# A hybrid decoder step: two-head prompt steps, chunked top-k, norms by halves, 32-column decode blocks, pages within the value stage

### What is the reference?

```python
x = layer_norm(ALPHA * x + 0.5 * swiglu(x, ffn1_wi, ffn1_wo))        # norm 0
qa, ka, va, qb, kb, vb, qi, ki, wi = project(x, w_in)                 # ki has a small norm of its own
# prompt: mixer A, causal dilated windows (128,1), (512,4), (2048,16); mixer B, the 128 best keys
# decode: mixer A reads the cached K/V rows of those windows; mixer B reads pages, the 256 best of 2052 keys
s = relu(einsum('bthd,bsd->bths', qi, ki_all)); score = einsum('bths,bth->bts', s, wi)
_, idx = lax.top_k(score, k_sel)
o = concat(o_A, o_B)                                                  # both with a relative-position bias
x = layer_norm(ALPHA * x + o @ w_out)                                 # norm 1
x = layer_norm(ALPHA * x + 0.5 * swiglu(x, ffn2_wi, ffn2_wo))         # norm 2
x = x + (p @ ple_proj) * sigmoid(x @ ple_gate)
```

### What does the change do?

- Prompt attention takes two heads of a block in one step (32 steps): their scores use the partitions 0 to 63 and 64 to 127, their value products are interleaved into the two halves of a bank; the normalisation moves from ScalarE to VectorE.
- The decode scores of the indexer lie in 128 rows (four chunks of 512 or 544 columns by 32 queries). Each chunk makes a sorted list of 256, the lists are merged for the limit, and the chosen ones are marked in a third pass; all of it runs in the key stage.
- The norms work by halves of the tokens; the mean of the first six chunks is taken early, GpSimd adds the residual ahead, and the last output chunk and the first two units of the next product go half by half.
- The decode scores and values of mixer A use blocks of 32 columns; value rows load into one ring of seven.
- Mixer B of the decode rows runs inside the value stage; the page tile has keys and values in separate halves, so a page row of 512 B is written in two pieces of 256 B.
- At the start, the bias table is written to DRAM from ScalarE's queue, and the weight loads no longer stand behind it.

```diff
-            sp.wait_ge(S["rev_in"], 1)
-            sp.dma_start(REV_DRAM, spread(REV[:], 1, REV_COPIES)).then_inc(S["rev_out"], 16)
-            load_stage("wi1", 1, UP_ITERS, copies=2, copy0=-2)
+            load_stage("wi1", 1, 3)
+            load_stage("wi1", 3, 7, copies=3, copy0=-9)
+            load_stage("wi1", 7, UP_ITERS, copies=2, copy0=-2)
...
+        KVP = sb("kv_b_pages", [128, 2, DEC_BATCH * PAGES, HD], at=h_at)
...
-            eng.dma_start(KVP[:, q, :], cache_b[bass.ds(page, 1), :, 0:2 * HD].rearrange("o p n -> (o p) n")
+            eng.dma_start(KVP[:, :, q, :], cache_b[bass.ds(page, 1), :, 0:2 * HD].rearrange("o p (s n) -> (o p) s n", s=2)
                           ).then_inc(kv_in[g // 4 + 4 * (q % 2)], 16)
...
+            def load_values(m):
+                slot = value_slot(m)
+                if m >= VALUE_RING:
+                    sp.wait_ge(S["va_used"], (m - VALUE_RING) // 2 + 1)
+                elif slot < KEY_RING:
+                    sp.wait_ge(S["ka_t"], 56 - (55 - slot) % KEY_RING)
...
+            def add_square(which, m):
+
+                n = 7 * which + m + 1
+                pool.wait_ge(S["squared"], n)
+                if m == 1:
+                    pool.wait_ge(S["mean_ps"], which + 1)
+                    first = square_slot(which, 0)
+                else:
+                    pool.wait_ge(S["sq_added"], 6 * (which // 2) + m - 1)
+                    first = SUM[:]
+                nc.gpsimd.tensor_tensor(SUM[:], first, square_slot(which, m), ALU.add).then_inc(S["sq_added"], 1)
...
+            def affine(which, h, k):
...
+                act.wait_ge(S["zed"], n)
+                g, b = LN[:, 2 * which, k:k + 1], LN[:, 2 * which + 1, k:k + 1]
+                nc.scalar.activation(half(Y, k, h), half(Y, k, h), ACT.Identity, bias=b, scale=g
+                                     ).then_inc(S["xn_done"], 1)
+                act.wait_ge(S["xn_done"], n)
+                nc.scalar.activation(half(XH, k, h), half(Y, k, h), ACT.Copy).then_inc(S["xh_ln"], 1)
...
-                    nc.scalar.activation(l, l, ACT.Copy, scale=SMALL[:, 40 + k % 4:41 + k % 4]).then_inc(S["probs_done"], 1)
...
+            def variance(which, h):
+
+                dve.wait_ge(S["stat_ps"], 2 * which + h + 1)
+                bank = BANK[6 + h]
+                mean, power = bank[:, HALF + QUARTER:HALF + 2 * QUARTER], bank[:, HALF:HALF + QUARTER]
+                own.done(v.tensor_copy(STAT[:, h, :], mean))
+                own.done(v.tensor_tensor(STAT[:, h, :], STAT[:, h, :], STAT[:, h, :], ALU.mult))
+                v.scalar_tensor_tensor(STAT[:, h, :], power, LN_EPS, STAT[:, h, :], ALU.add, ALU.subtract
+                                       ).then_inc(S["var_sb"], 1)
...
+            def normalise(m):
+
+                dve.wait_ge(S["exp_done"], 2 * m + 2)
+                c, nk = 38 + 2 * m % 6, 128 * (m % 4 + 1)
+                own.done(v.reciprocal(SMALL[:, c + 6:c + 8], SMALL[:, c:c + 2]))
+                for h2 in range(2):
+                    l = LP[(2 * m + h2) % 6][:, 0:nk]
+                    v.tensor_scalar_mul(l, l, SMALL[:, c + 6 + h2:c + 7 + h2]).then_inc(S["probs_done"], 1)
...
-                if n % 4 == 0:
-                    own.done(v.max(SMALL[0:32, 24:32], SC[:]))
-                elif n % 4 == 2:
-                    own.done(v.match_replace(SC[:], SMALL[0:32, 24:32], SC[:], TAKEN))
-                    dec_rounds += 1
...
+            def list_rounds(first, last):
+
+                if first == 0:
+                    own.done(v.tensor_copy(SCW[:], SC[:, 0:CHUNK_COLS]))
+                for r in range(first, last):
+                    top = TOP[:, 8 * r:8 * r + 8]
+                    own.done(v.max(top, SCW[:]))
+                    own.done(v.match_replace(SCW[:], top, SCW[:], TAKEN))
...
+            def mark_rounds(first, last):
+
+                for r in range(first, last):
+                    own.done(v.match_replace(SC[:], TOP[:, 8 * r:8 * r + 8], SC[:], PASSED))
...
-                while dec_rounds < TOPK_DEC // 8 - 4 * (3 - a):
-                    take_eight(SC[:], SMALL[0:32, 24:32])
-                    dec_rounds += 1
-                if a == 3:
-                    taken_to_mask(SC[:]).then_inc(S["topk_dec_done"], 1)
-                dve.wait_ge(S["ka_sc"], 14 * (a + 1))
+                if a == 0:
+                    list_rounds(0, 16)
+                elif a == 1:
+                    list_rounds(16, 32)
+                    merge_lists()
+                    left_per_chunk()
+                elif a == 2:
+                    mark_rounds(0, 32)
+                    v.tensor_scalar(SC[:], SC[:], PASSED_LIMIT, NEG, ALU.is_ge, ALU.mult).then_inc(S["topk_dec_done"], 1)
...
+            def last_chunk(which, high, low):
+
+                u0, parts, tiles = ((FIRST["wo1"] + 14, 2, UNIT_TILES), (FIRST["w_out"] + 7, 1, KD),
+                                    (FIRST["wo2"] + 14, 2, UNIT_TILES))[which]
+                pe.wait_ge(S["y_part"], PART * which + 6)
+                for h in range(2):
+                    for part in range(parts):
+                        if h == 0:
+                            pe.wait_ge(S["lo_ready"], u0 + part + 1)
+                        for t in range(tiles):
+                            k = tiles * part + t
+                            last = tile_half(BANK[2 + h], (u0 + part) % 2, t, half(high, k, h), half(low, k, h),
+                                             k == 0, k == tiles * parts - 1)
+                            if h == 1 and k == 5:
+                                stats(which, 0)
+                            if h == 1 and k == 13:
+                                spread_rstd(which, 0)
+                        if h == 1:
+                            last.then_inc(S["unit_used"], 1)
+                    if h == 0:
+                        last.then_inc(S["last_half"], 1)
+                if parts == 1:
+                    spread_rstd(which, 0)
+                    stats(which, 1)
+
+            def first_units(which):
+
+                u0 = FIRST[("w_in", "wi2", "gate")[which]]
+                mid = which == 1
+                pe.wait_ge(S["centred"], 7 * which + 7)
+                for h in range(2):
+                    for u in range(2):
+                        if h == 0:
+                            pe.wait_ge(S["lo_ready"], u0 + u + 1)
+                        if u == 1:
+                            pe.wait_ge(S["y_last"], 2 * which + h + 1)
+                        for k in range(KD):
+                            if u == 0:
+                                pe.wait_ge(*rest_done(which, h, k))
+                            last = tile_half(BANK[2 * u + h], (u0 + u) % 2, k, half(XH, k, h), half(XL, k, h),
+                                             k == 0, k == KD - 1)
+                            if h == 0 and u == 0 and k == 2 and not mid:
+                                stats(which, 1)
+                            if h == 0 and u == 0 and k == (3 if mid else 6):
+                                spread_rstd(which, 1)
+                        if which == 2 and h == 1:
+                            last = embed(u0, u)
+                        if h == 1:
+                            last.then_inc(S["unit_used"], 1)
+
...
-            def scores(n):
+            def scores(m):
+                for h2 in range(2):
+                    n = 2 * m + h2
+                    if m >= 2:
+                        pe.wait_ge(S["logits_done"], n - 3)
+                    lo = slice(64 * h2, 64 * h2 + 64)
+                    if q < HEADS_A // 2:
+                        keys = PROJ[lo, C_KA + q, 0:nk]
+                    else:
+                        keys = KB2[lo, 0:nk] if h2 else PROJ[lo, C_KV, 0:nk]
+                    mm(SCORE_BANK[n % 4][:, 0:nk], PROJ[lo, C_QA + q, 128 * i:128 * i + 128], keys,
+                       start=True, stop=True).then_inc(S["sc_ps"], 1)
+
...
+            def values(m):
+                q, i = m // 4, m % 4
+                if i == 0 and q >= 2:
                     pe.wait_ge(S["o_sb"], q - 1)
-                pe.wait_ge(S["pt_sb"], n + 1)
+                pe.wait_ge(S["pt_sb"], 2 * m + 2)
                 for j in range(i + 1):
-                    val = VP[:, j, 64 * h:64 * h + 64] if h < HEADS_A else VBT[:, j, HD:128]
-                    last = mm(BANK[4 + q % 2][base:base + 64, 128 * i:128 * i + 128], val,
-                              PTS[:, n % 2, 128 * j:128 * j + 128], start=j == 0, stop=j == i)
+                    for h2 in range(2):
+                        h = 2 * q + h2
+                        val = VP[:, j, 64 * h:64 * h + 64] if h < HEADS_A else VBT[:, j, HD:128]
+                        last = mm(BANK[4 + q % 2][64 * h2:64 * h2 + 64, 128 * i:128 * i + 128], val,
+                                  PTS[:, m % 2, h2, 128 * j:128 * j + 128], start=j == 0, stop=j == i)
+                last.then_inc(S["pv_done"], 2)
...
-                for c in range(6):
```

(168 more changed lines are left out.)

1145 lines of the change are left out of this document (658 added, 487 removed).

### What does the profiler show before the change?

The page is one execution under the profiler, slowest core; times in us unless marked ns, Lnnn a source line. Parts: engine busy times, 40 slices in busy tenths (PEclk is TensorE's granted clock), DMA queues, the critical chain, the costliest instruction groups (busy, mean ns, idle before and its releaser), DMA issues.

```text
span 1761.6 us, 29189 instructions
## 1 busy us (share of the span) xinstructions
PE 1634.5 (93%) x11295; PEld 1419.6 (81%) x11295; DVE 693.0 (39%) x1112; ACT 461.2 (26%) x836; POOL 574.3 (33%) x344
## 2 busy tenths in 40 slices
PE   6699999999598999999999999987799999999778
PEld 5699999999397789555578874467699999999668
DVE  4122212322712467565774743137512212233454
ACT  1122222111322332444553441002322222211231
POOL 4243344343432222000234112024444334343342
PEclk8899999999698999555899998999799999999879
DMA  5965556663235224200048735736065556765201
GB/s 165 248 221 195 198 194 246 228 229 118 90 85 169 73 74 138 84 18 19 26 141 261 214 115 164 237 124 207 21 212 193 195 192 216 271 208 176 73 21 62
DMA packets 94592, 269.42 MB, mean 153 GB/s; under 512 B 28097, under 2 KB 36546, under 8 KB 93992
## 3 DMA queue, kind: packets, MB, share of 16 engines
q1 hardware_dynamic: 90920, 259.86, 45.5%
q0 software_dynamic: 3584, 8.39, 1.8%
HBM read 259.58 MB, written 109.10 MB: 209 GB/s over the span
## 4 chain that ended last, share of the span: by engine, by line
PE 84%; DVE 6%; issue 4%; SPq 2%; POOL 1%; ACT 1%; DMA 1%; DVEq 0%; ACTq 0%; POOLq 0%
PE bank L1212 19%; PE bank L1216 19%; PE bank L1214 18%; PE bank L1611 5%; PE bank L1491 5%; PE bank L1467 3%; PE bank L1448 3%; PE bank L1505 3%; PE bank L1456 2%; DVE x_new L910 1%; PE bank L1292 1%; PE bank L1347 1%; POOL x_rest L506 1%; DMA w_raw<-in_w_w_in 1%; DVE y L903 1%
## 5 line engine op out<-in xcount | busy, mean ns | idle before, releaser
L496 POOL TENSOR_TENSOR w_rest<-w_raw,w_high 128x1024 fp32r<-128x1024 f32 (+2 forms) x162 | 424.4, 2620 | 790.1 <-ACT w_high L624 790.1
L1212 PE MATMUL bank<-x_high,w_high 128*128 128x272 f32 x1952 | 426.2, 300 | 59.2 <-POOL x_rest L506 44.8
L1216 PE MATMUL bank<-x_high,w_rest 128*128 128x272 f32 x1952 | 412.9, 294 | 0.0
L1214 PE MATMUL bank<-x_rest,w_high 128*128 128x272 f32 x1952 | 412.2, 293 | 0.0
L624 ACT ACTIVATE w_high<-w_raw 128x1024 fp32r<-128x1024 f32 (+2 forms) x162 | 183.9, 1136 | 859.4 <-PE bank L1216 755.6
L1212 PEld LDWEIGHTS bank<-x_high,w_high 128*128 128x128 f32 x1952 | 314.0, 194 | 86.5 <-issue 57.2
L1214 PEld LDWEIGHTS bank<-x_rest,w_high 128*128 128x128 f32 x1952 | 316.6, 194 | 0.0
L1216 PEld LDWEIGHTS bank<-x_high,w_rest 128*128 128x128 f32 x1952 | 314.3, 194 | 0.0
L856 DVE SCALAR_TENSOR_TENSOR hidden<-silu_gate,bank 128x272 f32<-128x272 f32 x88 | 34.5, 434 | 420.8 <-ACT silu_gate L642 420.8
L1216 PE MATMUL bank<-hidden_high,w_rest 128*128 128x272 f32 x704 | 145.7, 288 | 0.0
L1212 PE MATMUL bank<-hidden_high,w_high 128*128 128x272 f32 x704 | 145.5, 288 | 0.0
(11 more groups left out here) (226 smaller groups left out, 1822.7 us busy)
## 6 DMA issues: line engine op xcount, KB each, us to landing
out_a_sample<-in_cache_a SPq DMA_DIRECT2D x73, 1344.0 KB
w_raw<-in_w_wi SPq DMA_DIRECT2D x88, 512.0 KB, 5.0
cache_a_ring<-in_cache_a SPq DMA_DIRECT2D x88, 384.0 KB, 4.1
w_raw<-in_w_wo SPq DMA_DIRECT2D x32, 704.0 KB, 4.5
w_raw<-in_w_w_in SPq DMA_DIRECT2D x26, 512.0 KB, 3.5
values_a<-in_cache_a SPq DMA_DIRECT2D x24, 384.0 KB, 3.8
w_raw<-in_w_gate SPq DMA_DIRECT2D x8, 640.0 KB, 3.8
idx_pages_ring<-in_cache_b SPq DMA_DIRECT2D x128, 32.0 KB, 1.8
```

The source lines that it names most:

```text
L496: nc.gpsimd.tensor_tensor(WL[:, s, 0:tiles, :], RAW[:, slot, 0:tiles, :], WH[:, s, 0:tiles, :].bitcast(F32), ALU.subtract).then_inc(S["lo_ ...
L1212: mm(banks[n][:, 0:HALF], wh, xh[n], start=start, stop=False)
L1214: mm(banks[n][:, 0:HALF], wh, xl[n], start=False, stop=False)
L1216: last = mm(banks[n][:, 0:HALF], wl, xh[n], start=False, stop=stop)
```

### How long did it take before?

| | us |
|---|---|
| median of 3 runs | 1759.53 (1752.64 to 1762.9) |
| single runs | 1762.9, 1752.64, 1759.53 |
| span of the profiled execution | 1761.6 |
| TensorE matmul busy | 1634.5 (93%) |
| TensorE weight load busy | 1419.6 (81%) |
| VectorE busy | 693.0 (39%) |
| GpSimd busy | 574.3 (33%) |
| ScalarE busy | 461.2 (26%) |
| HBM read, written | 259.58 MB, 109.10 MB |

### Faster or slower?

The edit saved 14.2% of the run time.

The changed kernel takes 1505.37 us, the median of four runs (1503.59 to 1506.47), against 1756.09 us for the kernel before in the same job (four runs, 1739.07 to 1762.9). The ratio is 0.8584 with a 95% interval of 0.852 to 0.8648. The profiled execution took 1506.47 us, its span of 1504.8 us is 256.8 us shorter than the span before.

What follows compares the result with a forecast made beforehand. TensorE was taken to bound nearly every touched stage except the start and the norms. Savings of 15 + 65 + 75 + 5 + 50 = 210 us gave about 1550 us, range 1490 to 1612.

Steps and rivals of the forecast that it cites:

- Prompt attention: Prompt attention, 190 us before: pairing heads nearly halves score and value products, but not transposes; 115 us expected, 75 off.
- The top-k rounds leaving the stage: VectorE in prompt attention: it gains the normalisation and loses half of the top-k rounds; no separate saving given.
- Norms: Three norms, windows of some 43 us: statistics under the last chunk, next units on half of x; 22 off each, 65 in all.
- Start: Start, 26 us of TensorE idle in 65: weight loads freed from the bias table; 15 us off.
- Keys: Key stage, 131 us with 106 us of transfers: 256 B pieces add, round operations of 0.6 us fit under; 5 us off.
- Mixer B and the values: Mixer B and values, 133 us together: TensorE's part falls below 67 us of value transfers; 83 for both, 50 off.
- The rival of the forecast: Whole kernel: rounds stay 2.3 us, paired heads don't overlap, smaller pieces eat the 50; 1,770 us; chance of slower 0.03.

### Why was the prediction right, and where its terms were off?

The forecast was 1550 us with a range of 1490 to 1612; the kernel took 1505.4. The direction and the mechanisms that it named held, but it had no price for the clock of TensorE, and the sum of the savings was 210 us where the traces show 257. The main cause of the shorter time is prompt attention, 96.6 of the 256.8 us: the paired products of two heads overlap on the array, the granted clock of TensorE is mostly full with them, and half of the top-k rounds no longer stand in VectorE's way there.

- **Prompt attention, forecast 75 us off (to 115), measured 96.6 (192.1 to 95.5).** This is the term that was mis-sized most. The forecast read the clock of 0.63 off the row of before and then counted only the overlap of score and value products. With the two heads taken apart again and nothing else changed, the stage took 212.8 us, TensorE busy 99% of a stretch of 204.6 us and the granted clock at 0.50 all through it; with the heads paired the stage's clock is 0.93. So the pairing with its clock is worth 117 us. How much of it is clock is an estimate: the last heads of the kernel before ran at the full clock at (893.2 - 860.9) / 4 = 8.1 us a head, while the stretch at 0.50 with the heads apart gives 204.6 / 16 = 12.8, so some 75 us for 16 heads are clock and the remaining 42 overlap. The kernel before had the lower clock for 140 us of the stage only, which by the same prices puts some 140 x (1 - 8.1 / 12.8) = 51 of the 96.6 us down to the clock. That the term came out above the forecast is the clock's doing by a further estimate: with the heads apart, scores and values took 170 us and transposes 49.7, so overlap alone at the lower clock would have given about 170 / 2 + 49.7 = 135 us, and not 115. The Trainium skill, "TensorEngine Tiling (Array Packing)", section "Theoretical Speedup", gives up to 2x for a dimension of 64 or less; the trace agrees: the value products of two heads take the 1.09 us that those of one head took at the same clock. The score products on 64 rows, of which the forecast had no row, overlap too: 4 records over 512 keys take 1.13 us, and 2 took 1.12 in the kernel before at the full clock.
- **The top-k rounds leaving the stage.** The forecast said that VectorE gains the normalisation and loses half of the rounds. Half was counted right (74 of the 148 us), and it was a condition for most of the gain: with 32 operations of 2.3 us put back on VectorE in prompt attention, VectorE was busy 142 us and the stage took 151.9, so 56.4 of the 96.6 us hung on it.
- **Norms, forecast 65 us, measured 59.6.** That the statistics run under the last chunk and that the next units start on half of x was the mechanism: with TensorE doing no products while a norm runs, and the other engines left as they are, 38.3 us of the 59.6 were lost again. The other 21.3 us stay without these products; the forecast hadn't told them apart, and no run undid the shorter chain of the other engines to show that they are its doing.
- **Start, forecast 15 us, measured 22.7.** The wait of 14.3 us for the split weights that stood behind the bias table is gone, and the clock of the first 65 us rose from 0.83 to 1.00, which the forecast had not counted. No run undid this part alone, so the account is read from the two traces.
- **Keys, forecast 5 us, measured 17.2.** The forecast held the stage, 126 us by its count, to 106 us of transfers with the pages in pieces of 256 B on top; the 20 us that this leaves for the pages were too much. In the key stage 16,384 such pieces took 18.8 ns each, 19.3 us over 16 DMA engines; the 8,192 of 512 B took 29.5 ns, 15.1 us: 4.2 us more. TensorE no longer sets the pace there (key products 38.2 us of busy time instead of 85.2), and the DMA engines went from 0.81 to 0.92 busy; the same transfers fit a shorter stage. The Trainium skill, "DMA: Bandwidth & Descriptors", section "Specifications", puts the least transfer for the full rate at 512 B; the trace agrees in direction, 256 / 18.8 = 13.6 bytes per ns against 17.4, but at this volume it costs little. The top-k rounds, 0.72 us each against the forecast 0.6, fit under the stage as expected (VectorE 90 of 111.5 us busy). This account too is read from the traces; no run undid it.
- **Mixer B and the values, forecast 50 us, measured 60.8.** The forecast put both at 83 us, bound by the transfers; they take 79.2 with the DMA engines 0.87 busy. With mixer B moved behind the values the two took 118.6 us, so the move under the transfers is 39.4 of the 60.8. That the value products had to become cheaper for it is argued from the rows: they were 88 us of TensorE (43.6 + 32.5 + 12.0), more than the whole 79.2, and are 30.5 (25.8 + 4.7). With their order alone changed, three in a row on the same columns, the stage took 9.8 us more.

The rival of the forecast, a slower kernel at 1770, had three conditions, and none came: a round operation fell from 2.3 to 0.72 us with the width, the heads overlap, and the smaller pieces cost 4.2 us.

What stays open is why the clock came back with the pairing. The changed kernel and the one with the heads apart show that it did, by a single run of the latter. But in the kernel before, the clock rose 140 us into prompt attention, in the middle of the unpaired heads, and stayed full for the last 48.5 us of the stage; what raised it there is not shown. The share of clock and overlap in the 117 us is an estimate, as no kernel ran unpaired products at the full clock for a whole stage.

### What carries over to other kernels?

A TensorE that is 95% busy at a granted clock near 0.5 is not at its limit: look at the clock of each stage first. A change of the products' order can move the clock as well as the work, as it did here (0.50 with the heads apart, 0.93 paired). Products on 64 rows or 64 columns, or blocks of 32 columns, should stand next to each other in the instruction order, since with one head's products between those of the other the overlap was gone (212.8 us instead of 95.5, with the lower clock). Before work is paired on one engine, see which engine would set the pace next: here VectorE had to lose 74 us of rounds for 56.4 of the 96.6 us, and an engine-bound phase (mixer B) belongs under a transfer-bound one (the values; 39.4 us here).

### What did the runs show of the hardware?

- The granted clock stayed at the lower level for 204.8 us on end while TensorE was 99% busy with single products of 64 rows or 64 columns and transposes; with the same products in pairs it was 0.93 over the stage, though TensorE was only 81% busy (76.9 of 95.5 us). In the kernel before, unpaired heads ran at the lower level for 140 us (TensorE 96% busy) and then at the full one for 48.5 us (91% busy).
- The time of MAX8 and MATCH_REPLACE8 went by the columns and hardly by the rows: 2.3 us for 32 rows by 2080, 0.72 us for 128 rows by 544 or 552, about as many scores.
